# First norm from rows of its own beside the second down product, and two of three norms transposed by DMA in the later tiles

**Trace summary.** How to read it: one execution, slowest core, us unless ns; L and a number is a source line. 1 busy time by engine, 2 the same in 40 slices (tenths; PEclk the granted TensorE clock), 3 DMA queues, 4 the chain that set the end, 5 groups by cost and what they waited for, 6 DMA issues and landing times.

```text
span 2459.4 us, 36080 instructions; the slowest of 8 cores (2435.4 to 2459.4 us)
## 1 busy us (share of the span) xinstructions
PE 2357.0 (96%) x12188; PEld 1118.4 (45%) x12188; DVE 805.0 (33%) x1301; ACT 794.4 (32%) x1521; POOL 349.1 (14%) x481
## 2 busy tenths in 40 slices
PE   6989999879999799998999999999999999999998
PEld 3345444334444344444444454444544444444443
DVE  2144321422323323234232342315332162352322
ACT  2136221252311442215322262214522155235221
POOL 2142111411112201123000220003000040030000
PEclk9999999989999899999999999999999999999999
DMA  9969999989799886988769765686445374454372
GB/s 205 168 109 185 191 150 168 160 192 177 136 179 185 218 177 132 205 176 248 182 137 225 183 204 152 163 204 221 139 125 172 116 236 146 130 156 139 112 223 86
DMA packets 119407, 418.74 MB, mean 170 GB/s; under 512 B 13760, under 2 KB 17984, under 8 KB 119232
## 3 DMA queue, kind: packets, MB, share of 16 engines
q0 software_dynamic: 41136, 147.38, 38.6%
q1 hardware_dynamic: 76800, 266.37, 34.2%
q10 hardware_dynamic: 1296, 2.69, 0.5%
HBM read 505.03 MB, written 58.72 MB: 229 GB/s over the span
## 4 chain that ended last, share of the span: by engine, by line
PE 87%; DMA 9%; DVE 2%; issue 2%; ACT 0%; SPq 0%; DVEq 0%; ACTq 0%; POOLq 0%
PE ps L313 48%; PE ps L324 23%; PE ps L336 7%; PE ps L543 4%; DMA y<-h 4%; DMA h<-x 2%; DMA ring<-wf 2%; PE ps L295 2%; DVE R L980 0%; PE ps L448 0%; DVE xnb L897 0%; DVE R L982 0%; PE ps L466 0%; PE ps L429 0%; PE ps L450 0%
## 5 line engine op out<-in xcount | busy, mean ns | idle before, releaser
L313 PE MATMUL ps<-xnT,ring 128*128 128x512 bf16 x5632 | 1242.3, 380 | 1.1 <-DVE xnT L926 1.1
L313 PEld LDWEIGHTS ps<-xnT,ring 128*128 128x128 bf16 x5632 | 547.6, 98 | 643.9 <-issue 5.2
L324 PE MATMUL ps<-ring,actT 128*128 128x512 bf16 x2816 | 624.6, 382 | 11.1 <-DMA ring<-wf 11.1
L934 DVE TENSOR_TENSOR actT<-silu,ps 128x512 bf16<-128x512 f32 x352 | 241.9, 687 | 977.1 <-PE ps L313 859.2
L324 PEld LDWEIGHTS ps<-ring,actT 128*128 128x128 bf16 x2816 | 276.0, 99 | 342.1 <-issue 23.7
L689 ACT ACTIVATE silu<-ps 128x512 f32<-128x512 f32 x352 | 210.7, 599 | 676.5 <-PE ps L313 667.3
L1170 POOL DMA_DIRECT2D ring<-wf x280 | 149.0, 538 | 1278.6 <-PE ps L313 750.8
L336 PE MATMUL ps<-ring,xmT 128*128 128x512 bf16 x1280 | 301.7, 388 | 13.3 <-DMA ring<-scr 13.1
L940 DVE SCALAR_TENSOR_TENSOR h<-ps,h 128x512 f32<-128x512 f32 x128 | 88.5, 691 | 455.6 <-PE ps L324 455.6
L649 ACT ACTIVATE xnb<-h 128x1024 bf16<-128x1024 f32 x96 | 101.8, 1061 | 344.9 <-DVE h L940 103.2
L336 PEld LDWEIGHTS ps<-ring,xmT 128*128 128x128 bf16 x1280 | 123.9, 100 | 150.5 <-issue 24.8
(11 more groups left out here) (72 smaller groups left out, 1126.7 us busy)
## 6 DMA issues: line engine op xcount, KB each, us to landing
ring<-scr SPq DMA_DIRECT2D x360, 512.0 KB, 5.1
ring<-wf POOLq DMA_DIRECT2D x280, 512.0 KB, 16.4
scr<-ring SPq DMA_DIRECT2D x80, 512.0 KB, 9.7
h<-x SPq DMA_DIRECT2D x32, 512.0 KB, 8.8
y<-h SPq DMA_DIRECT2D x32, 512.0 KB, 8.6
gain<-gains ACTq DMA_DIRECT2D x4, 512.0 KB, 11.0
rope<-c_rope SPq DMA_DIRECT2D x8, 256.0 KB, 5.5
bands<-c_bands POOLq DMA_DIRECT2D x1, 384.0 KB, 23.2
```

The source lines that it names most:

```text
L313: r = e.matmul(out=psum[2 * (f % 2) + half][:], lhsT=w[:, half, kc, :], rhs=xnT[:, kc, :], start=(kc == 0), stop=(kc == KC - 1))
L324: r = e.matmul(out=psum[4 + tt][:], lhsT=actT[:, f, tt * 128:(tt + 1) * 128], rhs=w[:, m % 4, :], start=(f == 0), stop=(f == NF - 1))
L934: e.tensor_tensor(out=actT[:, f, :], in0=silu_t[f % 2][:], in1=psum[2 * (f % 2) + 1][:], op=ALU.mult).then_inc(s_act, 1)
```

**Old kernel.**

| what | before |
|---|---|
| median of 3 runs | 2458.79 us |
| the profiled execution | 2461.0 us, span of its slowest core 2459.4 us |
| spans of the 8 cores | 2435.4 to 2459.4 us |
| PE busy | 2357.0 us (96%) |
| DVE, ACT, POOL busy | 805.0 us (33%), 794.4 us (32%), 349.1 us (14%) |
| chain that ended last | PE 87%, DMA 9%, DVE 2%, issue 2% |
| of this DMA | y<-h 4%, h<-x 2%, ring<-wf 2% |
| PE idle between 440 and 580 us | 14.3 us until DVE R L980, 11.1 us until ACT v_tok L703 |
| transposes of the norms (L295) | x768, 216/219/314 ns min/median/max, overlapping |
| DMA of x and y | h<-x x32, 512 KB, 8.8 us to landing; y<-h x32, 8.6 us |

**Reference program.**

```python
h = x                                             # (8, 4096, 1024)
h = h + 0.5 * swiglu(rmsnorm(h, ffn1_norm), w1a, w3a, w2a)      # first FFN, width 2816
u = rmsnorm(h, mix_norm)
u_pool, q, k, v, g = split(u @ w_in)              # 5 x 512 columns
a = pool_mixer(u_pool, pool_w, pool_scale)        # trailing means, windows 2, 4, 8, 16
b = retention(q, k, v, g, ret_norm)               # chunks of 128, rotary q and k, gate silu(g)
h = h + concat(a, b) @ w_out
h = h + 0.5 * swiglu(rmsnorm(h, ffn2_norm), w1b, w3b, w2b)      # second FFN
y = rmsnorm(h, final_norm)

def swiglu(x, w1, w3, w2): return (silu(x @ w1) * (x @ w3)) @ w2
```

**Change tried.** The first norm of tiles 2 to 7 leaves the projections of the tile before. It now stands beside the second down product one stage earlier, and reads x from `xs`, two groups of rows laid over `qkT`, filled by loads of their own; the rows of x that the residual sum needs are loaded to `hbuf` later, and VectorE waits for them only in the first down product. Norms are numbered in order of execution. From number 11 on, those that are not the mixer's (first norm of tiles 4 to 7, FFN norm of tiles 3 to 7) are transposed by DMAs that ScalarE issues, from `xnb` straight to `xnT`; the others stay with TensorE. The stores of y and the loads of x move in SyncE's order. The diff, cut to its core:

```diff
+        xs = qkT[:].rearrange("p a b c -> p (a b c)").bitcast(F32).rearrange("p (r d) -> p r d", r=2)
...
+        ND = 11
...
+        def by_dma(n):
+            return n >= ND and n not in nm_set
...
+        def wait_xT(e, n, tt):
+            if by_dma(n):
+                e.wait_ge(xT_sem[tt], 16 * (dma_no(n) + 1))
+            else:
+                e.wait_ge(s_xTd if tt % 2 else s_xTa, 2 * pe_no(n) + 1 + tt // 2)
...
# TensorE
             for i in range(last):
-                projections(i, True)
+                projections(i, i == 0)
...
-                    if tt == 0:
-                        e.wait_ge(s_silu, a_end)
-                    if tt == 1:
-                        e.wait_ge(s_act, a_end)
-                    tr(n2_idx(i), tt, 0)
+                    if not by_dma(n2_idx(i)):
+                        if tt == 0:
+                            e.wait_ge(s_silu, a_end)
+                        if tt == 1:
+                            e.wait_ge(s_act, a_end)
+                        tr(n2_idx(i), tt, 0)
...
                         down(i, 1, dh, tt)
+                        if by_dma(n1_idx(i + 2)):
+                            continue
+                        if dh == 0 and tt == 1:
+                            e.wait_ge(s_silu, (a_idx(i, 1) + 1) * NF)
+                            tr(n1_idx(i + 2), 0, 0)
+                        if dh == 0 and tt == 2:
+                            e.wait_ge(s_act, (a_idx(i, 1) + 1) * NF)
+                            tr(n1_idx(i + 2), 1, 0)
+                        if dh == 1 and tt < 2:
+                            tr(n1_idx(i + 2), 2 + tt, 0)
...
# ScalarE
                 if i >= 4:
-                    e.wait_ge(s_tr, i - 3)
+                    if by_dma(n - 1):
+                        e.wait_ge(xT_sem[tt], 16 * dma_no(n))
+                    else:
+                        e.wait_ge(s_tr, 4 * pe_no(n - 1) + tt + 1)
...
+            def transpose(ti, ff, tt):
+                n = n2_idx(ti) if ff else n1_idx(ti)
+                if by_dma(n):
+                    e.wait_ge(s_pa, a_idx(ti, ff) * 2 * NF)
+                    e.wait_ge(s_xnb, 4 * n + tt + 1)
+                    e.dma_start_transpose(out=xnT[:, :, tt * 128:(tt + 1) * 128],
+                                          in_=xnb[:, tt, :]).then_inc(xT_sem[tt], 16)
...
                 for tt in range(NTT):
                     norm2(i, tt)
-                evict_T(xnT, n2_idx(i), 0, 0)
-                evict_T(xnT, n2_idx(i), 2, 0)
+                    if tt >= 1:
+                        transpose(i, 1, tt - 1)
+                transpose(i, 1, 3)
+                evict_xnT(i, 1, 0)
+                evict_xnT(i, 1, 2)
...
+                norm1(i + 2, 0)
+                norm1(i + 2, 1)
+                transpose(i + 2, 0, 0)
+                transpose(i + 2, 0, 1)
+                evict_xnT(i + 2, 0, 0)
+                norm1(i + 2, 2)
+                norm1(i + 2, 3)
+                transpose(i + 2, 0, 2)
+                transpose(i + 2, 0, 3)
+                evict_xnT(i + 2, 0, 2)
                 for tt in range(NTT):
                     final_norm(i, tt)
...
# VectorE
+                if ti >= 2 and ff == 0 and dh == 0:
+                    e.wait_ge(x_sem[hb][tt], 16 * (ti // 2 + 1))
...
-                for tt in range(NTT):
-                    add_down(i, 1, 0, tt)
+                norm1(i + 2, 0)
+                norm1(i + 2, 1)
+                add_down(i, 1, 0, 0)
+                add_down(i, 1, 0, 1)
+                add_down(i, 1, 0, 2)
+                if not by_dma(n1_idx(i + 2)):
+                    evict_T(xnT, n1_idx(i + 2), 1, 0)
+                add_down(i, 1, 0, 3)
+                norm1(i + 2, 2)
+                norm1(i + 2, 3)
                 add_down(i, 1, 1, 0)
                 add_down(i, 1, 1, 1)
+                if not by_dma(n1_idx(i + 2)):
+                    evict_T(xnT, n1_idx(i + 2), 3, 0)
...
# SyncE
+            def load_xs(ti, tt):
+                e.wait_ge(s_o, 4 * (ti - 1))
+                if ti > 2 or tt >= 2:
+                    e.wait_ge(s_xnb, 4 * n1_idx(ti) + tt - 1 if tt >= 2 else 4 * n1_idx(ti - 1) + tt + 3)
+                r0 = ti * T + tt * 128
+                e.dma_start(out=xs[:, tt % 2, :], in_=x[r0:r0 + 128, :]).then_inc(xs_sem[tt % 2], 16)
...
-                if st == "in" and 1 <= ti < last:
-                    if k == 4:
-                        store_y(ti - 1, 0)
-                        load_x(ti + 1, 0)
-                        store_y(ti - 1, 1)
-                        load_x(ti + 1, 1)
-                    if k == 6:
-                        store_y(ti - 1, 2)
-                        store_y(ti - 1, 3)
-                    if k == 8:
-                        load_x(ti + 1, 2)
-                        load_x(ti + 1, 3)
+                if st == "a2" and ti < last - 1 and k == 10:
+                    load_xs(ti + 2, 0)
+                    load_xs(ti + 2, 1)
+                if st == "b2" and ti < last - 1 and k == NG - 1:
+                    load_xs(ti + 2, 2)
+                    load_xs(ti + 2, 3)
+                if st == "in" and 1 <= ti < last and k == 9:
+                    for tt in range(NTT):
+                        store_y(ti - 1, tt)
+                if st == "a1" and ti >= 2 and k == 4:
+                    for tt in range(NTT):
+                        load_x(ti, tt)
```

More of the change, by code:

```diff
@@ L107, in build_nc @@
         o_sem = [[sem(f"o{b}_{t}") for t in range(NTT)] for b in range(2)]
+        xs_sem = [sem("xs0"), sem("xs1")]
         rope_sem = [sem("rp0"), sem("rp1")]
@@ L119, in build_nc @@
         s_xnb = sem("s_xnb")
+        xT_sem = [sem(f"xT{i}") for i in range(NTT)]
         s_tr = sem("s_tr")
@@ L185, in build_nc, with dma_no, pe_no @@
         h_idx = {key: i for i, key in enumerate(h_order)}
+        nm_set = {nm_idx(ti) for ti in range(NT)}
+        def by_dma(n):
+            return n >= ND and n not in nm_set
+        def dma_no(n):
+            return sum(by_dma(m) for m in range(n))
+        def pe_no(n):
+            return n - dma_no(n)
+        def wait_xT(e, n, tt):
[3 more added lines that the diff above has]
+                e.wait_ge(s_xTd if tt % 2 else s_xTa, 2 * pe_no(n) + 1 + tt // 2)
         def h_done(kind, ti, dh, tt):
@@ L291, in tr @@
                 if tt >= 2:
-                    e.wait_ge(s_xTa if tt == 2 else s_xTd, 2 * n + 1)
+                    e.wait_ge(s_xTa if tt == 2 else s_xTd, 2 * pe_no(n) + 1)
                 pbf = psum[base + tt % 2][:].bitcast(BF)
@@ L302, in gate_up @@
                     n = n2_idx(ti) if ff else n1_idx(ti)
-                    e.wait_ge(s_xTa, 2 * n + 2)
-                    e.wait_ge(s_xTd, 2 * n + 2)
+                    for tt in range(NTT):
+                        wait_xT(e, n, tt)
                 w = need("a2" if ff else "a1", ti, f)[:].rearrange("p (a k f) -> p a k f", a=2, k=KC)
@@ L330, in project @@
                 if fi == 0:
-                    e.wait_ge(s_xTa if c % 2 == 0 else s_xTd, 2 * n + c // 2 + 1)
+                    wait_xT(e, n, c)
                 for half in range(2):
@@ L374, in projections @@
                         if ti == last and c == 0:
-                            e.wait_ge(s_xTa, 2 * nm_idx(ti) + 2)
+                            wait_xT(e, nm_idx(ti), 2)
                     else:
@@ L381, in projections @@
                         if ti == last and c == 0:
-                            e.wait_ge(s_xTd, 2 * nm_idx(ti) + 2)
+                            wait_xT(e, nm_idx(ti), 3)
                     else:
@@ L596, in tensor_program @@
                             if tt == 0:
-                                e.wait_ge(s_xTa, 2 * nm_idx(i + 1) + 2)
+                                wait_xT(e, nm_idx(i + 1), 2)
                             if tt == 1:
-                                e.wait_ge(s_xTd, 2 * nm_idx(i + 1) + 2)
+                                wait_xT(e, nm_idx(i + 1), 3)
                             if tt >= 2:
@@ L625, in tensor_program @@
                 down(last - 1, 1, 0, tt)
[L626 to L630, removed]
+                if not by_dma(n2_idx(last)):
+                    if tt == 0:
+                        e.wait_ge(s_silu, a_end)
+                    if tt == 1:
+                        e.wait_ge(s_act, a_end)
+                    tr(n2_idx(last), tt, 0)
             for tt in range(NTT):
@@ L643, in scalar_program, with norm @@
         def scalar_program(e):
-            def norm(n, hb, tt):
+            def norm(n, src, tt):
                 i = 4 * n + tt
                 if i >= 4:
-                    e.wait_ge(s_tr, i - 3)
+                    if by_dma(n - 1):
+                        e.wait_ge(xT_sem[tt], 16 * dma_no(n))
+                    else:
+                        e.wait_ge(s_tr, 4 * pe_no(n - 1) + tt + 1)
                     e.wait_ge(s_rstd, i - 3)
-                e.activation(out=xnb[:, tt, :], in_=hbuf[hb][:, tt, :], func=AF.Square,
```

(51 more changed lines are left out.)

**Estimate beforehand.** The prediction took TensorE to bound the kernel, at 96% of the span. From 2459 us it took 16 us for transposes and 41 us for early stalls, giving about 2402 us, range 2375 to 2445 us.

**After the run.** Faster: a run takes 2.7% less time than it did.

| | before | after |
|---|---|---|
| median | 2458.72 us | 2390.7 us |
| ratio | 1 | 0.9726, 95% interval 0.9713 to 0.9738 |
| span of the slowest core, profiled | 2459.4 us | 2388.6 us |
| PE busy | 2357.0 us (96%) | 2329.5 us (98%) |
| chain: y<-h, h<-x | 4.1%, 2.3% | no y<-h among its long pieces, h<-x 0.8% (the first load of the run), qkT<-x (rows of their own) 0.7% |

68 us less. The bytes grew by 22 MB: 24 more loads of x of 512 KB and 36 transposes of 256 KB.

The account below looks back on a forecast made before the run.

Parts of the forecast that it names:

- TensorE bounds the kernel, so PE work and PE stalls are what counts: Whole kernel: TensorE takes 96% of the span, so the gain is the PE work removed and the PE stalls lifted.
- 36 groups of transposes at 0.45 us are worth 16 us: First norm of tiles 4 to 7, FFN norm of tiles 3 to 7: transposes by DMA save TensorE 16 us.
- The early stalls come from loads of x behind the stores of y, and leave: First three periods: x waits for stores from the same buffer; ending this recovers 41 us of 64 us excess.
- 14 + 18: First two periods: the us expected back in them, out of 41 us over three periods, clock included.
- part of the wait would come back at the weights' casts: First three periods: 301, 288 and 258 us of DMA work remain, so some wait returns there.
- Moving the norm was counted only as the end of a wait: Projections: the norm leaves VectorE's and ScalarE's order there, so the wait on x goes; no separate size given.
- The transposes would cost 1 or 2 us: First down product: four 256 KB DMA transposes must land within about 38 us; expected cost no more than 1 or 2 us.
- the rival of 15 us and more for each: Second FFN and weight loads: slow, serialized DMA transposes delay both, about 2520 us; slower by over 2% had chance 0.10.

**Why the prediction was right, and which terms were off.**

**The main cause.** The change made the kernel 68 us faster (2458.7 to 2390.7 us, ratio 0.9726). Most of it, 51 us, is that the first norm no longer reads a buffer whose load waits for the stores of y and no longer stands in the projections. Three parts add up to the 68, counted in this order, and each is uncertain by 7 to 10 us. With rows of its own for the first norm and the norm left in the projections, the kernel had a ratio of 0.989: the end of the wait behind the stores gives 27 us (the stores and the residual's loads stood where the change has them; with the stores alone put back, the changed kernel was no slower, ratio 0.9707). With all of the change but the DMA transposes it had 0.9793, 51 us faster than before: that the norm and the loads of its rows stand outside the projections gives 24 us more; which of these two gives how much was not run. And 36 groups of transposes leave TensorE, 16.5 us. The last part depends on the others, as the same 36 groups cost 14 us in the kernel before.

**TensorE bounds the kernel, so PE work and PE stalls are what counts.** Right. In the first three periods TensorE's waits fell from 54.5 to 13.5 us, and the granted clock rose from 0.96, 0.96 and 0.98 to 0.99 and 1.00. After the change a late period has 287.23 us of PE work in 287.42 us. The clock had fallen where TensorE stood still: the stretch with the first stall, 446 to 574 us, ran at 0.91, the one from 254 to 361 us at 1.00. With the stalls gone, about 11 of the 54 us came from it: the three periods shrank by 54.0 us (943.25 to 889.26), the waits by 41.0, the removed transposes (one norm of these periods) are 1.8, and the rest is faster matmuls (PE busy fell by 12.9 us, 1.8 of them the transposes).

**36 groups of transposes at 0.45 us are worth 16 us.** Right in size: with them back on TensorE a late period was 3.58 us longer, eight groups at 0.45 us, and the whole kernel 16.5 us by the ratios. The forecast left out a condition, the place of issue. The same 36 groups by DMA in the kernel before made it 14 us slower (ratio 1.0056), because the first norm's transposes were then issued from the midst of ScalarE's work for the projections, and one issue held ScalarE for 4.72 us while TensorE waited for the gate. With only the FFN norm's 20 groups by DMA, issued where ScalarE has nothing that TensorE waits for, the kernel before became 9.3 us faster, 20 x 0.45 = 9. In the change the longest issues stand beside the second down product, where ScalarE has slack: two pairs of them held it for 16.14 and 11.94 us ahead of the projections of tile 3, and TensorE waited 2.3 us there in all. That the term came out is owed to this place, which the forecast did not weigh.

**The early stalls come from loads of x behind the stores of y, and leave.** Right as a mechanism: rows that wait for no store took TensorE's wait on the state update, with the norm left in the projections, from 24.3 to 5.9 us. The size was too small. The forecast recovered 41 of the 64 us by which the first three periods exceeded a late one; 54.0 us were, less 1.8 for transposes, 52. The third period came out as forecast, 9.2 us against 9; the first two gave 43 us, against 14 + 18 = 32. The step that was mis-sized is that part of the wait would come back at the weights' casts: these waits rose by 3.2 us only (5.5 to 8.7). The DMA work of the first two periods had been put at 301 + 288 = 589 us; they took 596.74 us, at a DMA share of 0.97, where the forecast sum left them 608. Near this bound, more of the idle share could be used than was allowed for.

**Moving the norm was counted only as the end of a wait.** Wrong by what it left out. A late period has no stall on x, and still shrank by 2.15 us with the same number of matmuls (293.15 to 291.00 us), once the norm stood elsewhere; with rows of its own but the norm left in the projections it stayed at 293.1. The norm's passes stood in VectorE's and ScalarE's order before the state update and among the copies that GpSimd's rotation of q waits for; the trace of before showed the waits, 0.9 and 0.8 us, and the sum did not have them. Over the three late periods this is 6.5 us. If the early ones have the same 2.15 us each, which was not measured apart, another 6.5 of their 52 us are of this kind and only about 5 are the wait that did not come back. The place of the loads mattered in the early periods too: with own rows loaded among the projections' weight blocks, the waits for blocks were 16.2 us on the mean core against 8.7 before, and with these loads behind all blocks 12.6 us, with 6.0 us on v in addition; after the change they are 1.0 us, and none on v.

**The transposes would cost 1 or 2 us, and 20 us each at worst.** The low figure holds, and the rival of 15 us and more for each, with 20 us lost in each of five tiles, does not. A transpose of 256 KB took 6.4 us to land (median), the longest 21.4, and no wait for one stands in TensorE's list of any core. (With the first norm's transposes issued in the projections there were such waits on six of the eight cores, at most 5.2 us in all.) What they did cost came by another way than the forecast's, which looked at their landing: behind the long issues TensorE waited 2.3 us more for the rotation of q on the slowest core (4.1 against 1.8 without DMA transposes), and on six of the eight cores 0.3 us or less. The Trainium skill, "Advanced Engine Details and Errata", section "X-Bar Transpose (TRN2)", says that DMA transposes run as fast as regular DMAs. As far as the two can be compared here, the trace agrees: with the FFN norm's transposes alone, 256 KB landed in 3.7 us where a plain load of 256 KB (the tables of the rotation, from HBM) took 5.4, and in the kernel after it was 6.4 against 5.9.

**The sum.** 41 + 16 = 57 us forecast, 68 measured. In the profiled runs the slowest core's span fell by 70.8 us: the three early periods gave 54.0, the three late ones 17.1 (10.7 for 24 groups of transposes, 6.5 for the norm's place), and the end behind them 3.7 (8 groups), while the first period began 4.1 us later than before, for a reason that no run shows. Against the forecast that is 11 us more in the early periods and 6.5 in the late ones, less these 4.1 us; the rest is rounding and the difference between spans and medians. Both misses lay on the same side. The slowest core alone spreads from 2386.48 to 2394.34 us between runs, so no finer split is claimed.

**What to carry to other kernels.**

When a buffer is freed by a store and refilled by a load, the reader waits for both in a row; a small landing place for what is needed early, with the large copy loaded later, takes the pair off the path. Here that paid even though it reads 12.6 MB a second time and the DMA engines are then busy for 0.97 of the first two periods. Put the loads and the passes into a stage whose consumers have slack: with the norm and its loads inside the projections neither order of the loads gave more than 27 of the 51 us. A DMA transpose frees TensorE at 0.45 us a group, but its issue holds the engine that makes it, so issue it where that engine's next work is not waited for.

**What the runs showed of the hardware.**

- The issue of a DMA transpose of 128 x 1024 bf16 held ScalarE's queue for 1.23 us at least and 14.2 us at most in the kernel after (median 1.35; the trace calls the time after it "issue"). With 20 of them, in the first down product, the longest was 2.98 us. What a long one waits for, the profile does not show. Two of them on ScalarE's timeline after the change (start, us, then what; in brackets the idle time before); the chain puts 9.96 of the 11.94 us on the second, from 1043.25, just after VectorE had written its rows:

```profile
1041.27 11.94 ACTq L731 DMA_TRANSPOSE xnT<-xnb  x2
1053.37 1.06 ACT L713 ACTIVATE junk<-h 128x1024 bf16<-128x1024 f32 x1 [11.93 <-issue]
```

The final norm stood behind them, and TensorE took no harm but for 2.3 us of waits on q.

- Landing times grew off the path: the rows of x to the residual's buffer took 18.3 us (8.8 before) and the stores of y 12.6 us (8.6 before) on the median, and the kernel became faster all the same.
- DMA engines that counted as busy for 0.94 of the first period at 171 GB/s and for 0.90 of the second at 179 moved 194 GB/s over both at a share of 0.97 after the change. A busy share alone is no measure of the bytes that are still to be had.
